# Cross attention's scores as three rounded products of split queries and keys

**Profiler page.** The page is one execution under the profiler, slowest core; times in us unless marked ns, Lnnn a source line. Parts: engine busy times, 40 slices in busy tenths (PEclk is TensorE's granted clock), DMA queues, the critical chain, the costliest instruction groups (busy, mean ns, idle before and its releaser), DMA issues. The chain is left out here.

```text
span 2115.9 us, 36325 instructions
## 1 busy us (share of the span) xinstructions
PE 2105.4 (100%) x13030; PEld 1856.4 (88%) x13030; DVE 1306.5 (62%) x1949; ACT 812.3 (38%) x1546; POOL 1552.4 (73%) x1390
## 2 busy tenths in 40 slices
PE   9999999999999999999999999999999999999998
PEld 7899988888888899998889998886878888999987
DVE  6876796695444576664376666456872546676533
ACT  5255312034223355541245552134362334555312
POOL 7778897667973778788778887785757557788864
PEclk9999999999999999999999999999999999999999
DMA  5333333223331333333233333332322212333332
GB/s 200 114 120 115 100 95 121 90 80 97 126 104 50 95 101 115 106 101 123 90 99 106 106 110 101 99 100 75 105 89 91 80 61 87 117 101 115 100 95 85
DMA packets 115417, 215.04 MB, mean 102 GB/s; under 512 B 12832, under 2 KB 14400, under 8 KB 115008
## 3 DMA queue, kind: packets, MB, share of 16 engines
q1 hardware_dynamic: 111024, 202.03, 29.9%
q10 hardware_dynamic: 4240, 10.99, 1.5%
HBM read 208.77 MB, written 4.19 MB: 101 GB/s over the span
## 5 line engine op out<-in xcount | busy, mean ns | idle before, releaser
L527 POOL TENSOR_TENSOR w_split<-w_raw,w_split 128x512 fp32r<-128x512 f32 (+1 forms) x486 | 670.3, 1379 | 41.4 <-ACT w_split L1801 1.1
L603 PE MATMUL ps<-x,w_split 128*128 128x512 f32 (+1 forms) x1766 | 682.1, 386 | 0.3 <-DVE tg L2197 0.2
L605 PE MATMUL ps<-x,w_split 128*128 128x512 f32 (+1 forms) x1766 | 674.1, 382 | 0.0
L604 PE MATMUL ps<-x,w_split 128*128 128x512 f32 (+1 forms) x1766 | 673.9, 382 | 0.0
L517 POOL TENSOR_SCALAR w_split<-w_raw 128x512 fp32r<-128x512 f32 x482 | 335.1, 695 | 351.6 <-PE ps L605 336.9
L813 PE MATMUL ps<-x,w_split 128*128 128x264 f32 (+1 forms) x1904 | 535.1, 281 | 1.1 <-DVE ps L2300 1.0
L815 PE MATMUL ps<-x,w_split 128*128 128x264 f32 (+1 forms) x1904 | 535.1, 281 | 0.0
L814 PE MATMUL ps<-x,w_split 128*128 128x264 f32 (+1 forms) x1904 | 533.5, 280 | 0.0
L603 PEld LDWEIGHTS ps<-x,w_split 128*128 128x128 f32 x1766 | 331.8, 188 | 74.0 <-issue 9.4
L605 PEld LDWEIGHTS ps<-x,w_split 128*128 128x128 f32 x1766 | 331.9, 188 | 64.9
L604 PEld LDWEIGHTS ps<-x,w_split 128*128 128x128 f32 x1766 | 332.0, 188 | 64.7 <-issue 1.4
(11 more groups left out here) (342 smaller groups left out, 2476.0 us busy)
## 6 DMA issues: line engine op xcount, KB each, us to landing
w_raw<-in_stream SPq DMA_DIRECT2D x758, 256.0 KB, 2.8
arena<-in_memT ACTq DMA_DIRECT2D x2, 1024.0 KB, 5.8
s_tables<-kv ACTq DMA_DIRECT2D x4, 512.0 KB, 3.0
arena<-s_tables ACTq DMA_DIRECT2D x4, 512.0 KB, 4.4
out<-h ACTq DMA_DIRECT2D x6, 256.0 KB, 2.3
h<-in_xT SPq DMA_DIRECT2D x4, 256.0 KB, 4.8
h<-in_xT SPq DMA_DIRECT2D x2, 512.0 KB, 6.1
w_raw<-in_stream SPq DMA_DIRECT2D x5, 128.0 KB, 5.0
```

Of the source, the lines that this page charges most:

```text
L527: pool.tensor_tensor(lo, x, hi.bitcast(F32), ALU.subtract).then_inc(split_ready if half else S("half_split"), 1)
L603: pe.matmul(dst, wh, xh, start=start, stop=False)
L604: pe.matmul(dst, wh, xl, start=False, stop=False)
L605: return pe.matmul(dst, wl, xh, start=False, stop=stop)
```

**Old kernel.**

| | before |
|---|---|
| time, median of 3 executions | 2118.63 us (2118.48 to 2120.15) |
| span of the profiled execution | 2115.9 us |
| TensorE products busy | 2105.4 us (100%) |
| VectorE busy | 1306.5 us (62%) |
| ScalarE busy | 812.3 us (38%) |
| GpSimd busy | 1552.4 us (73%) |
| granted TensorE clock | 9 (90% or more) in each of 40 slices |

**Computes.**

```python
def cross_attn(hn, mem_n, wq, wk, wv, wo):
    Bsz, L, _ = hn.shape            # 1, 512
    M = mem_n.shape[1]              # 256
    q = (hn @ wq).reshape(Bsz, L, XA_HEADS, XA_HEAD_DIM) * XA_HEAD_DIM ** -0.5   # 4 heads of 256
    k = (mem_n @ wk).reshape(Bsz, M, XA_HEADS, XA_HEAD_DIM)
    v = (mem_n @ wv).reshape(Bsz, M, XA_HEADS, XA_HEAD_DIM)
    s = jnp.einsum('bqhd,bmhd->bhqm', q, k).astype(jnp.float32)
    p = jax.nn.softmax(s, axis=-1).astype(hn.dtype)
    o = jnp.einsum('bhqm,bmhd->bqhd', p, v).reshape(Bsz, L, XA_HEADS * XA_HEAD_DIM)
    return o @ wo
```

**Modification.** Queries and keys are split as the weights are: ScalarE copies each into a rounded upper part, and VectorE subtracts it to get the lower part, in place. The scores of a head become 24 rounded products instead of eight fp32 products. For each layer ScalarE gets 12 more copies of 128x512 and VectorE 12 more subtractions of 128x512. The scores of head 0 now wait for the lower part of query tile 1; TensorE does the scores of head 1 after query tiles 4 and 5 rather than between them. Two semaphores, `xa_hi` and `xa_lo`, count all the parts in a fixed order: four of keys, values 0 and 1, the eight query tiles, values 2 and 3.

```diff
+XA_ORDER = [f"k{i}" for i in range(4)] + ["v0", "v1"] + [f"q{t}" for t in range(8)] + ["v2", "v3"]
+def xa_part(l, name):
+    return len(XA_ORDER) * l + XA_ORDER.index(name) + 1
...
                 def scores(hd):
-                    pe.wait_ge(S("proj_out"), base + 2 * hd + 2)
+                    pe.wait_ge(S("xa_lo"), xa_part(l, f"q{2 * hd + 1}"))
                     if hd == 0:
-                        pe.wait_ge(S("kv_out"), 12 * (l + 1))
                         pe.wait_ge(S("std_ready"), n + 1)
...
-                            m = pe.matmul(ps[:, XS_BANKS[hd % 2] + qb // 2, (qb % 2) * MEM:(qb % 2 + 1) * MEM],
-                                          Pt[2 * hd + c][:, qb * P:(qb + 1) * P], KT[:, 2 * hd + c, :],
-                                          start=(c == 0), stop=(c == 1))
+                            t, tc = 2 * hd + c, slice(qb * P, (qb + 1) * P)
+                            m = mm3(ps[:, XS_BANKS[hd % 2] + qb // 2, (qb % 2) * MEM:(qb % 2 + 1) * MEM],
+                                    query_part(t, 0)[:, tc], query_part(t, 1)[:, tc],
+                                    key_part(t, 0), key_part(t, 1), c == 0, c == 1)
...
                 scores(0)
                 query(4)
+                query(5)
                 scores(1)
-                query(5)
                 turn(0)
                 scores(2)
                 query(6)
...
# ScalarE, in cross(l)
+                def keys():
+                    act.wait_ge(S("kv_out"), 12 * (l + 1))
+                    for i in range(4):
+                        act.activation(key_part(2 * i, 0, T), kv[:, i * T:(i + 1) * T], ACT.Copy).then_inc(S("xa_hi"), 1)
+                def query(t):
+                    act.wait_ge(S("proj_out"), XQ_BASE[l] + t + 1)
+                    act.activation(query_part(t, 0), Pt[t], ACT.Copy).then_inc(S("xa_hi"), 1)
...
+                keys()
                 value(0)
                 value(1)
+                for t in range(4):
+                    query(t)
                 exps(0)
+                query(4)
+                query(5)
                 exps(1)
                 copies(0)
                 exps(2)
+                query(6)
+                query(7)
+                upper(0)
+                copies(1)
                 value(2)
                 value(3)
-                upper(0)
-                copies(1)
...
# VectorE, in cross(l)
+                def key_lower(i):
+                    dve.wait_ge(S("xa_hi"), xa_part(l, f"k{i}"))
+                    dve.tensor_tensor(key_part(2 * i, 1, T), kv[:, i * T:(i + 1) * T],
+                                      key_part(2 * i, 0, T).bitcast(F32), ALU.subtract).then_inc(S("xa_lo"), 1)
+                def query_lower(t):
+                    dve.wait_ge(S("xa_hi"), xa_part(l, f"q{t}"))
+                    dve.tensor_tensor(query_part(t, 1), Pt[t], query_part(t, 0).bitcast(F32), ALU.subtract
+                                      ).then_inc(S("xa_lo"), 1)
...
-                for t in range(4):
-                    tile_out(at, t)
+                for i in range(4):
+                    key_lower(i)
                 value_lower(0)
                 value_lower(1)
+                tile_out(at, 0)
+                tile_out(at, 1)
+                query_lower(0)
+                query_lower(1)
+                tile_out(at, 2)
+                query_lower(2)
+                tile_out(at, 3)
+                query_lower(3)
                 front(0)
                 normalise(0)
                 tile_out(at, 4)
+                query_lower(4)
+                tile_out(at, 5)
+                query_lower(5)
                 front(1)
-                tile_out(at, 5)
                 weights_lower(0)
                 normalise(1)
                 front(2)
                 normalise(2)
                 tile_out(at, 6)
+                query_lower(6)
                 tile_out(at, 7)
-                value_lower(2)
-                value_lower(3)
+                query_lower(7)
                 lower(0)
                 weights_lower(1)
+                value_lower(2)
                 front(3)
                 weights_lower(2)
                 normalise(3)
+                value_lower(3)
                 lower(1)
```

More of the change, by code:

```diff
@@ L244 @@
 A_GAINED = 14 * T
+A_QHI = 16 * T
+A_KHI = A_QHI + 8 * T
 def seven_units(f):
@@ L294, in build_trunk @@
         raw = sb("w_raw", [P, 2, BLK])
+        kv_base = nc.sbuf_base
         kv = sb("kv", [P, 8 * T])
+        ar_base = nc.sbuf_base
         ar = sb("arena", [P, ARENA])
+        kv_r = nc.alloc_sbuf_tensor_at("kv_rounded", [P, 4 * T], F32R, offset=kv_base)
+        ar_r = nc.alloc_sbuf_tensor_at("arena_rounded", [P, A_KHI + 4 * T], F32R, offset=ar_base)
         tg = sb("tg", [P, 2, T])
@@ L362, in split_v, with query_part, key_part @@
             return chunk.rearrange("p (m c d) -> p m c d", m=2, c=2)
+        def query_part(t, part):
+            at = t * T if part else A_QHI + t * T
+            return ar_r[:, at:at + T]
+        def key_part(c, part, n=MEM):
+            return kv_r[:, c * MEM:c * MEM + n] if part else ar_r[:, A_KHI + c * MEM:A_KHI + c * MEM + n]
         def value_of(hd):
@@ L1282, in outputs @@
                 def outputs(hd, between=None):
-                    pe.wait_ge(S("xv_lo"), 4 * l + hd + 1)
+                    pe.wait_ge(S("xa_lo"), xa_part(l, f"v{hd}"))
                     if hd == 2:
@@ L1995, in value @@
                         act.wait_ge(S("block_done"), XQ_AT[l] + 8)
-                    act.activation(split_v(hd, 0), value_of(hd), ACT.Copy).then_inc(S("xv_hi"), 1)
+                    act.activation(split_v(hd, 0), value_of(hd), ACT.Copy).then_inc(S("xa_hi"), 1)
+                def keys():
[5 more added lines that the diff above has]
+                    act.activation(query_part(t, 0), Pt[t], ACT.Copy).then_inc(S("xa_hi"), 1)
                 def upper(hd):
@@ L2982, in value_lower @@
                 def value_lower(hd):
-                    dve.wait_ge(S("xv_hi"), 4 * l + hd + 1)
+                    dve.wait_ge(S("xa_hi"), xa_part(l, f"v{hd}"))
                     dve.tensor_tensor(split_v(hd, 1), value_of(hd), split_v(hd, 0).bitcast(F32), ALU.subtract
-                                      ).then_inc(S("xv_lo"), 1)
-                for t in range(4):
-                    tile_out(at, t)
+                                      ).then_inc(S("xa_lo"), 1)
[6 more added lines that the diff above has]
+                    dve.tensor_tensor(query_part(t, 1), Pt[t], query_part(t, 0).bitcast(F32), ALU.subtract
+                                      ).then_inc(S("xa_lo"), 1)
+                for i in range(4):
+                    key_lower(i)
                 value_lower(0)
                 value_lower(1)
+                tile_out(at, 0)
[6 more added lines that the diff above has]
+                query_lower(3)
                 front(0)
```

**After the run.** The kernel now needs 0.73% more time.

The changed kernel takes 2135.32 us (median, 2134.6 to 2135.5), the kernel before 2118.63 us: a ratio of 1.0073 (95% interval 1.0062 to 1.0084), so 16.7 us more.

The account below looks back on a forecast made before the run. TensorE, busy for the whole span, sets the time. Per layer 6.5 us of first wait plus 2 us of later waits less 2.6 us saved makes 5.9 us, about 12 us for two layers: 2130.5 us, range 2125 to 2136 us.

Parts of the forecast that it names:

- What bounds the kernel: TensorE, so its waits and its savings both count in full: Whole span: TensorE is always busy, VectorE's work around the scores is hidden, so every microsecond saved or stood still counts.
- The first scores wait about 6.5 us behind VectorE: Head 0's scores: six key and value subtractions (7.1 us) come first, so they start near 630 instead of 623.4.
- What follows the wait goes on at full speed: Scores after the wait: 24 products a head taken at 0.117 us each, 2.8 us; the sum had no clock term.
- The products save 0.65 us a head: Scores: eight fp32 products take 3.45 us, 24 rounded ones 2.8 us; saves 0.65 us a head, 2.6 us a layer.
- About 1 us of waiting before query tile 6: Query tile 6 waits for head 0's softmax weights behind head 1's exponentials, with less work between: about 1 us more.
- Another 1 us before the last softmax: Later subtractions ahead of the last softmax cost perhaps another 1 us.
- The way to the other side, 2113.5 us if the subtractions fitted in VectorE's wait ahead of the reciprocal: Key and value subtractions done before the reciprocal's input arrives: only the 5.2 us saving left, 2113.5 us; faster given 0.03.

**Why the prediction was right, and where it was short.**

The forecast was slower, 2130.5 us within 2125 to 2136; measured were 2135.3 us against 2118.6 before, inside the range but 4.8 us above the forecast. The mechanism of the main term came true, one cost was missing from the sum, and one term in it did not exist.

*What bounds the kernel: TensorE, so its waits and its savings both count in full.* Right. The two cross attentions account for 15.7 of the 17.1 us between the profiled spans, and the terms read from TensorE alone add up to 7.7 us of 7.9 us in layer 0 and 7.5 of 7.8 in layer 1.

*The first scores wait about 6.5 us behind VectorE.* Right in mechanism and size: 6.8 us. This is the main cause of the slower time. Six key and value subtractions, of which the first scores need only one, were put in front of the two query tiles. With VectorE's order alone changed, so that the other five came behind the operands of the first scores, the kernel took 2120.9 us instead of 2135.3 us, and the wait 1.2 us. The size came out right in part by luck, as two errors cancel: the six subtractions took 8.1 us and not 7.1, while the two query subtractions took 1.3 us, the lower end of 1.2 to 2.4.

*What follows the wait goes on at full speed.* This was the step that failed; the sum took it as given. After 6.8 us without a product TensorE's granted clock was 0.50 (1.2 GHz), and head 0's 24 products took 5.15 us in layer 0 and 4.97 us in layer 1 instead of 2.87: 4.4 us in all. With the wait filled by products whose result is thrown away, the clock stayed at 1.00, the same products took 2.98 us, and the kernel took 2130.1 us. That 4.4 is near the 4.8 us between forecast and result is partly chance: the wait before the last softmax that the sum had and the kernel hasn't gives back 2 us, and 1.4 us of the loss lie outside the two cross attentions. The trace of before couldn't show it in this stage, as TensorE never stood still there; at its very end, where TensorE has no more products, the mean granted clock was 0.65 over 2110 to 2116 us.

*The products save 0.65 us a head.* Nearly: 3.46 - 2.87 = 0.59 us, 2.4 instead of 2.6 us a layer. The products of 256 columns start 0.120 us apart, not 0.117: I had worked from those of 248 columns (0.115). Their weight loads are busy in the whole stretch too (2.87 of 2.87 us); whether these set the distance was not tested.

*About 1 us of waiting before query tile 6.* Right: 0.96 us. *Another 1 us before the last softmax.* Wrong: no wait is there, and from 678 to 684 us TensorE was busy for 6.00 of 6.00 us. The value subtraction placed ahead of it took 0.68 us rather than 1.2; GpSimd stood still then.

*The way to the other side, 2113.5 us if the subtractions fitted in VectorE's wait ahead of the reciprocal.* It didn't come: the first key subtraction started at 619.95, behind the reciprocal, as in VectorE's list. But the saving is real: with the subtractions sorted by who needs them first, tile 4 projected ahead of the first scores, and the copies of the first softmax weights ahead of the next exponentials, a layer took 1.0 us less than before the change, with one wait of 1.2 us left, and the kernel 2117.2 us against 2119.2 us on the same chip (ratio 0.9992, up to 1.0001, so no sure gain). A kernel without that last wait would reach about 2115 us, an estimate (2117.2 less twice 1.2); it was not run.

**What to carry to other kernels.**

When work moves to an engine off the critical path, its busy share says nothing; what counts is what stands in its list ahead of the next result that the bounding engine waits for. Put each piece just ahead of its first reader, and follow every reader: with the first wait repaired and nothing else looked at, a wait of 2.4 us came up at a later head. And price a new wait of the bounding TensorE at more than its length: here 6.8 us of standing still cost 2.1 to 2.3 us more in the products behind it, while behind waits of 1.0 to 2.4 us the granted clock stayed at 1.00.

**What the runs showed of the hardware.**

**The clock after a wait.** It fell in the 6.8 us wait of each layer (0.87 on average over it, 0.50 behind it) and came back after products from 630.8 to 635.8 us in layer 0 and from 1682.5 to 1687.1 us in layer 1. In the wait of 1.0 us before query tile 6 it stayed at 1.00, and so it did in the 1.2 us before the first scores, with VectorE's order changed, and in the 2.4 us before head 2's scores, with query tile 4 ahead of the first scores as well.

**VectorE and GpSimd slow each other.** The subtraction of two operands in SBUF, 128x512, took 1.38 us on average while GpSimd was splitting weights (four in 5.51 us) and 0.69 us when GpSimd stood still. GpSimd's own instructions grew as well. Its timeline in the kernel after, beside VectorE's subtractions:

```profile
618.65 1.30 POOL L550 TENSOR_TENSOR w_split<-w_raw,w_split 128x512 fp32r<-128x512 f32 x1
619.92 0.62 POOL L540 TENSOR_SCALAR w_split<-w_raw 128x512 fp32r<-128x512 f32 x1
620.63 1.59 POOL L550 TENSOR_TENSOR w_split<-w_raw,w_split 128x512 fp32r<-128x512 f32 x1
622.19 1.06 POOL L540 TENSOR_SCALAR w_split<-w_raw 128x512 fp32r<-128x512 f32 x1
623.33 1.58 POOL L550 TENSOR_TENSOR w_split<-w_raw,w_split 128x512 fp32r<-128x512 f32 x1
624.89 1.05 POOL L540 TENSOR_SCALAR w_split<-w_raw 128x512 fp32r<-128x512 f32 x1
626.02 1.57 POOL L550 TENSOR_TENSOR w_split<-w_raw,w_split 128x512 fp32r<-128x512 f32 x1
638.99 0.62 POOL L540 TENSOR_SCALAR w_split<-w_raw 128x512 fp32r<-128x512 f32 x1 [11.39 <-PE ps L628]
```

The two that GpSimd starts before VectorE is at the keys (619.95) take 1.30 and 0.62 us, those beside the key and value subtractions 1.6 and 1.06 us. From 627.6 GpSimd waits for TensorE, and there VectorE's query subtractions run at 0.69 us. The products with `rstd`, which read one operand from PSUM, are different: in the kernel before three of them took 1.89 us, 0.63 each, beside GpSimd's 0.62 and 1.29 us. The Trainium skill, "SBUF — State Buffer", section "SBUF: two separate sides", says that a VectorE instruction with two SBUF inputs and a GpSimd instruction that reads SBUF share a pair of ports as an exclusive lock. These rows agree in that both engines take longer beside each other; whether one is blocked for whole instructions of the other they don't settle. Of the 6.8 us wait about 4 us would be the price of this contention (six subtractions in 8.1 us, against six times 0.69), an estimate from these rows: no run took the contention alone away.
